# Tokens and vectors brought in on feature partitions, lambda vectors loaded behind the weights, small tiles padded

### What is the reference?

```python
D_MODEL = 1024
def first_block(x, meta_tokens, g_mix, ..., w_in_attn, ...):
    h = jnp.concatenate([meta, x], axis=1)            # 272 tokens
    for layer in range(DEPTH):                        # attention, then short convolution
        hn = rms_norm(h, g_mix[layer])
        h = h + mixer(hn, ...)                        # first: hn @ w_in_attn, fox and MLA heads
        h = h + sq_relu_mlp(rms_norm(h, g_mlp[layer]), ...)
    return h[:, N_META:]

def second_block(x, rel_bias, ...):                   # differential attention, then mLSTM
    lam = exp(sum(lq1 * lk1)) - exp(sum(lq2 * lk2)) + lambda_init
    bias = rel_table[t5_causal_bucket(dist)]          # as a product with a one-hot table
    ...
    return rmsnorm(h, final_norm)
```

### What does the change do?

The host passes the tokens with features on partitions (`h_in`), the vectors already turned beside the identity (`vecs`), and the bias table beside its one-hot table (`rel_in`). Tokens and the first weight group are loaded in halves. The first two blocks are multiplied half by half over the input parts, the product for the bias moves behind the third block, the sums of the norm behind the fourth. Blocks 4 and 5 get PSUM banks 6 and 7 (bank 0 to 3 as before). The lambda vectors are loaded behind the fourth group of weights. Splits of blocks 4 to 7 move ahead of the norm. Some tiles of a few columns are made 16 columns wide.

```diff
         D_KEYS = 6
...
         xh, xl, yh, yl = (x2, 0), (x2, T), (y2, 0), (y2, T)
-        ident, ones = sb("ident", [P, P]), sb("ones", [P, P])
-        vrow_a, vrow_b = sb("vrow_a", [na, P]), sb("vrow_b", [nb, P])
-        vec_a, vec_b = sb("vec_a", [P, na]), sb("vec_b", [P, nb])
-        eps = sb("eps", [P, 3])
+        ones, vecs = sb("ones", [P, P]), sb("vecs", [P, VECS])
+        ident, vec_a, vec_b = vecs[:, 0:P], vecs[:, P:P + na], vecs[:, P + na:P + na + nb]
+        eps = sb("eps", [P, 16])
         lnv, rstd, rstd2 = sb("lnv", [P, T]), sb("rstd", [P, T]), sb("rstd2", [P, T])
         sq, acc = sb("sq", [P, 2, T]), sb("acc", [P, T])
         act_r, act_s = sb("act_r", [P, 2, T]), sb("act_s", [P, 2, T])
         tmp = sb("tmp", [P, 2, T])
+        rel_rows = act_r[0:HEADS, :, :].rearrange("p a t -> p (a t)")[:, 0:3 * P]
         lam = sb("lam", [P, 12])
         rel_dram = nc.dram_tensor("rel_dram", (HEADS, 3 * P), F32, kind="Internal").ap()
...
         with ExitStack() as s:
-            x_tok, meta_tok = sb("x_tok", [P, TS, D], F32, s), sb("meta_tok", [N_META, D], F32, s)
-            onehot, rel = sb("onehot", [BUCKETS + 1, 3 * P], F32, s), sb("rel", [BUCKETS + 1, HEADS], F32, s)
-            rel_rows = sb("rel_rows", [HEADS, 3 * P], F32, s)
+            rel_in = sb("rel_in", [BUCKETS + 1, HEADS + 3 * P], F32, s)
+            rel, onehot = rel_in[:, 0:HEADS], rel_in[:, HEADS:HEADS + 3 * P]
...
-            bd, gqs = sb("bd", [P, P], F32, s), sb("gqs", [P, 4], F32, s)
+            bd, gqs = sb("bd", [P, P], F32, s), sb("gqs", [P, 16], F32, s)
...
-            d_rt = sb("d_rt", [P, TS], F32, s)
+            d_rt = sb("d_rt", [P, 16], F32, s)[:, 0:TS]
...
-            m_row, m_rt = sb("m_row", [P, ML_HEADS, 2, S], F32, s), sb("m_rt", [P, TS], F32, s)
+            m_row, m_rt = sb("m_row", [P, ML_HEADS, 2, S], F32, s), sb("m_rt", [P, 16], F32, s)[:, 0:TS]
...
+            if o in (4, 5):
+                return o + 2
...
-            sp.dma_start(x_tok[:, :, :], d["x"][0].rearrange("(a p) n -> p a n", p=P)).then_inc(Z["x_in"], 16)
-            sp.dma_start(meta_tok[:, :], d["meta_tokens"]).then_inc(Z["x_in"], 16)
-            sp.dma_start(vrow_a[:, :], d["v_rows_a"]).then_inc(Z["vec_in"], 16)
-            sp.dma_start(vrow_b[:, :], d["v_rows_b"]).then_inc(Z["vec_in"], 16)
+            for n in range(2):
+                ks = slice(n * KB // 2, (n + 1) * KB // 2)
+                sp.dma_start(h_parts[:, ks, :], d["h_in"][:, ks, :]).then_inc(Z[("x_in", "x_right")[n]], 16)
             half = HEADS * FOX // 2
             fq, fk, fv = (COL_FQ + n * HEADS * FOX for n in range(3))
-            linear("a_in", wa, [fq, fk])
+            for n in range(2):
+                ks = slice(n * KB // 2, (n + 1) * KB // 2)
+                sp.dma_start(std(raw[0][:, :])[:, ks, :], kpn(wa)[:, ks, fq:fq + 2 * P]).then_inc(raw_ready[0] if n else Z["w_half"], 16)
+            load(G["a_in"] + 1, kpn(wa)[:, :, fk:fk + 2 * P])
             load(G["a_flog"], kpn(wa)[:, :, COL_FLOG:COL_FLOG + HEADS], width=HEADS)
-            linear("a_rest", wa, [fv, fq + half, fk + half, fv + half, 4 * P, 2 * P, 0])
+            rest = [fv, fq + half, fk + half, fv + half, 4 * P, 2 * P, 0]
+            load(G["a_rest"], kpn(wa)[:, :, fv:fv + 2 * P])
+            for n, name in enumerate(("attn_lambda_q1_2", "attn_lambda_k1_2", "attn_lambda_q2_2", "attn_lambda_k2_2")):
+                sp.dma_start(lam_in[:, n, :], bass.AP(d[name].tensor, 0, [[0, P], [1, DV]])).then_inc(Z["lam_in_s"], 16)
+            for n in range(1, len(rest)):
+                load(G["a_rest"] + n, kpn(wa)[:, :, rest[n]:rest[n] + 2 * P])
...
-            act.dma_start(ident[:, :], d["c_ident"]).then_inc(Z["const_in"], 16)
-            act.dma_start(onehot[:, :], d["c_onehot"]).then_inc(Z["rel_in"], 16)
-            act.dma_start(rel[0:BUCKETS, :], d["rel_bias_2"]).then_inc(Z["rel_in"], 16)
-            for n, name in enumerate(("attn_lambda_q1_2", "attn_lambda_k1_2", "attn_lambda_q2_2", "attn_lambda_k2_2")):
-                act.dma_start(lam_in[:, n, :], bass.AP(d[name].tensor, 0, [[0, P], [1, DV]])).then_inc(Z["lam_in_s"], 16)
+            act.dma_start(vecs[:, 0:P + na + nb], d["vecs"]).then_inc(Z["const_in"], 16)
+            act.dma_start(rel_in[:, :], d["rel_in"]).then_inc(Z["rel_in"], 16)
+            def x_high(k):
+                act.wait_ge(Z["x_in" if k < KB // 2 else "x_right"], 16)
+                A(at(xh, k, FULL), at(h, k, FULL), ACT.Copy, scale=gain(0, k)).then_inc(Z["x_hi"], 1)
+            def x_square(k):
+                act.wait_ge(Z["acc_ready"], max(k, 1))
+                A(sq[:, k % 2, 0:T], at(h, k, FULL), ACT.Square).then_inc(Z["sq_ready"], 1)
+            def first_hi(b, half):
+                act.wait_ge(raw_ready[0] if half else Z["w_half"], 16)
+                A(half_view(part_view(whi, b), half), half_view(raw_view(b), half), ACT.Copy).then_inc(w_hi if half else Z["w_first"], 1)
+            act.wait_ge(Z["const_in"], 16)
+            for half, ks in enumerate((range(6), range(6, KB))):
+                for k in ks:
+                    x_high(k)
+                for b in range(2):
+                    first_hi(b, half)
             for k in range(KB):
-                residual(0, k, FULL, (Z["pro_ev"], N_PRO + k + 1))
-                if k == 2:
-                    split_hi(0)
-            for b in range(1, RING):
+                x_square(k)
+                if k in (1, 2):
+                    split_hi(1 + k)
+            for b in range(4, 8):
                 split_hi(b)
             act.wait_ge(Z["lam_dot"], 2)
             A(lam[:, 2:4], lam[:, 0:2], ACT.Exp).then_inc(Z["lam_exp"], 1)
-            act.dma_start(rel_dram, rel_rows[:, :]).then_inc(Z["rel_out"], 16)
-            act.wait_ge(Z["pro_t"], N_PRO + KB)
+            act.wait_ge(Z["rel_read"], 1)
+            act.dma_start(rel_dram, rel_rows).then_inc(Z["rel_out"], 16)
+            act.wait_ge(Z["rel_mm"], 1)
             act.dma_start(amask[:, :], d["c_mask"]).then_inc(Z["mask_in"], 16)
...
-                split_hi(B["a_in"] + j + RING)
+                if j >= 4:
+                    split_hi(B["a_in"] + j + RING)
...
                         A(at(ch, c, FULL), a_z(z_in(j))[:, 0:T], ACT.Copy, scale=g).then_inc(Z["c_hi"], 1)
+                        act.wait_ge(Z["rel_out"], 16)
                         A(LATENT_SQ[c], a_z(z_in(j))[:, 0:T], ACT.Square).then_inc(Z["c_sq"], 1)
...
-            V.memset(rel[BUCKETS:BUCKETS + 1, :], NEG).then_inc(Z["const_set"], 1)
             for n in range(2):
                 V.memset(tmp[:, n, :], 0.0).then_inc(Z["hid_ready"], 1)
-            dve.wait_ge(Z["pro_t"], 1)
-            V.tensor_copy(vec_a[:, :], PS[:, 0, 0:na]).then_inc(Z["pro_ev"], 1)
-            dve.wait_ge(Z["pro_t"], 2)
-            V.tensor_copy(vec_b[:, :], PS[:, 1, 0:nb]).then_inc(Z["pro_ev"], 1)
-            dve.wait_ge(Z["pro_t"], 3)
-            V.tensor_scalar(rel_rows[:, :], PS[0:HEADS, 2, 0:3 * P], float(DV) ** 0.5, None, ALU.mult).then_inc(Z["pro_ev"], 1)
-            for k in range(KB):
-                dve.wait_ge(Z["pro_t"], N_PRO + k + 1)
-                V.tensor_copy(at(h, k, FULL), PS[:, 4 + k % 4, 0:T]).then_inc(Z["pro_ev"], 1)
-                if k >= 1:
-                    low_part(0, k - 1, FULL)
-                if k == 3:
-                    split_lo(0)
-            low_part(0, KB - 1, FULL)
-            for b in range(1, RING):
+            def first_lo(b, half):
+                dve.wait_ge(w_hi if half else Z["w_first"], b + 1)
+                V.tensor_tensor(half_view(part_view(wlo, b), half), half_view(raw_view(b), half),
+                                f32(half_view(part_view(whi, b), half)), ALU.subtract).then_inc(w_lo if half else Z["w_first_lo"], 1)
+            for half, ks in enumerate((range(6), range(6, KB))):
+                for k in ks:
+                    low_part(0, k, FULL)
+                for b in range(2):
+                    first_lo(b, half)
+            split_lo(2)
+            split_lo(3)
+            dve.wait_ge(Z["rel_mm"], 1)
+            V.tensor_scalar(rel_rows, PS[0:HEADS, 5, 0:3 * P], float(DV) ** 0.5, None, ALU.mult).then_inc(Z["rel_read"], 1)
+            for b in range(4, 8):
                 split_lo(b)
             dve.wait_ge(Z["lam_in_s"], 64)
             for n in range(2):
                 V.tensor_tensor_reduce(out=lam_tmp[:, n, :], in0=lam_in[:, 2 * n, :], in1=lam_in[:, 2 * n + 1, :], scale=1.0,
@@ -1252,8 +1279,6 @@
...
-            dve.wait_ge(Z["pro_t"], N_PRO + KB)
-            dve.wait_ge(Z["rel_out"], 16)
...
                 a_read(j)
-                if j < A_LEAD - 1:
+                if 4 <= j < A_LEAD - 1:
                     split_lo(B["a_in"] + j + RING)
...
             sums(0, T)
-            pool.wait_ge(Z["pro_t"], N_PRO + KB)
             pool.wait_ge(Z["acc_ready"], 9)
+            pool.wait_ge(Z["rel_mm"], 1)
+            pool.wait_ge(Z["lam_dot"], 2)
```

(69 more changed lines are left out.)

### What does the profiler show before the change?

How to read it: one execution, slowest core, us unless ns; L and a number is a source line. 1 busy time by engine, 2 the same in 40 slices (tenths; PEclk the granted TensorE clock), 3 DMA queues, 4 the chain that set the end, 5 groups by cost and what they waited for, 6 DMA issues and landing times.

```text
span 1222.6 us, 23641 instructions
## 1 busy us (share of the span) xinstructions
PE 1205.4 (99%) x8096; PEld 1101.2 (90%) x8096; DVE 903.9 (74%) x1562; ACT 715.9 (59%) x1304; POOL 250.1 (20%) x260
## 2 busy tenths in 40 slices
PE   7999999999999999999999999999999999999997
PEld 5998999999999988888889998888889998888886
DVE  5788886555557988785569869776667988877764
ACT  4657756564444556664447876665445797666343
POOL 3000014220010114440011003442002811444000
PEclk9999999999999999999999999999999999999999
DMA  7514326655557556555556426656555644665550
GB/s 226 162 36 135 105 85 200 198 176 192 182 179 229 195 173 193 186 191 187 181 190 196 157 74 210 199 176 199 175 173 172 207 139 145 218 191 186 183 196 35
DMA packets 194922, 208.79 MB, mean 171 GB/s; under 512 B 6159, under 2 KB 183565, under 8 KB 194717
## 3 DMA queue, kind: packets, MB, share of 16 engines
q1 hardware_dynamic: 191861, 202.73, 52.0%
q10 hardware_dynamic: 2984, 5.06, 1.3%
HBM read 206.69 MB, written 2.64 MB: 171 GB/s over the span
## 4 chain that ended last, share of the span: by engine, by line
PE 88%; DVE 5%; ACT 4%; issue 2%; DMA 1%; ACTq 0%; DVEq 0%; SPq 0%
PE PS L1949 28%; PE PS L1950 14%; PE PS L1943 10%; PE PS L1944 10%; PE PS L1945 10%; PE PS L2526 2%; PE PS L2528 2%; PE PS L2527 2%; PE PS L2172 1%; PE PS L2194 1%; DVE wlo L1083 1%; PE PS L2128 1%; ACT whi L535 1%; PE PS L2290 1%; PE PS L2288 1%
## 5 line engine op out<-in xcount | busy, mean ns | idle before, releaser
L1083 DVE TENSOR_TENSOR wlo<-raw,whi 128x1024 fp32r<-128x1024 f32 x370 | 455.0, 1237 | 159.2 <-ACT whi L535 156.4
L535 ACT ACTIVATE whi<-raw 128x1024 fp32r<-128x1024 f32 x370 | 389.0, 1054 | 310.8 <-PE PS L1950 168.7
L1949 PE MATMUL PS<-x,whi 128*128 128x512 f32 x832 | 291.8, 395 | 0.2
L1950 PE MATMUL PS<-x,wlo 128*128 128x256 f32 x832 | 234.4, 282 | 0.0
L1943 PE MATMUL PS<-x,whi 128*128 128x258 f32 (+2 forms) x800 | 231.3, 289 | 1.1 <-DVE wlo L1083 1.1
L1944 PE MATMUL PS<-x,whi 128*128 128x258 f32 (+2 forms) x800 | 228.1, 285 | 0.0
L1945 PE MATMUL PS<-x,wlo 128*128 128x258 f32 (+2 forms) x800 | 227.0, 284 | 0.0
L1949 PEld LDWEIGHTS PS<-x,whi 128*128 128x128 f32 x832 | 156.3, 188 | 37.0 <-DVE x L1060 1.2
L1852 POOL TENSOR_TENSOR act_s<-act_r 128x256 f32<-128x256 f32 (+1 forms) x128 | 143.5, 1121 | 210.2 <-ACT act_r L597 149.2
L1949 PE MATMUL PS<-hid,whi 128*128 128x512 f32 x512 | 179.0, 396 | 0.2
L1832 POOL TENSOR_TENSOR acc<-acc,sq 128x256 f32<-128x256 f32 (+2 forms) x64 | 52.7, 823 | 587.8 <-ACT sq L579 249.2
(11 more groups left out here) (324 smaller groups left out, 2014.8 us busy)
## 6 DMA issues: line engine op xcount, KB each, us to landing
raw<-in_mlp_w SPq DMA_DIRECT2D x64, 1024.0 KB, 5.3
raw<-in_w_mlp_up SPq DMA_DIRECT2D x32, 1024.0 KB, 5.5
raw<-in_w_mlp_down SPq DMA_DIRECT2D x32, 1024.0 KB, 4.9
raw<-in_w_in_conv SPq DMA_DIRECT2D x12, 1024.0 KB, 5.2
raw<-in_attn_w_in SPq DMA_DIRECT2D x12, 1024.0 KB, 5.2
raw<-in_mlstm_w_in SPq DMA_DIRECT2D x12, 1024.0 KB, 5.4
raw<-in_w_in_attn SPq DMA_DIRECT2D x9, 1024.0 KB, 5.6
raw<-in_w_out_attn SPq DMA_DIRECT2D x4, 1024.0 KB, 5.3
```

The source lines that it names most:

```text
L535: A(part_view(whi, b), raw_view(b), ACT.Copy).then_inc(w_hi, 1)
L1083: V.tensor_tensor(part_view(wlo, b), raw_view(b), f32(part_view(whi, b)), ALU.subtract).then_inc(w_lo, 1)
L1949: mm(dst.rearrange("p (a t) -> p a t", a=2), std_cols(whi[b % RING], k), xs_both, start=first, stop=False)
L1950: return mm(dst[:, S:2 * S], std_cols(wlo[b % RING], k), xs_hi, start=False, stop=last)
```

### How long did it take before?

| | |
|---|---|
| median of 3 runs | 1226.66 us (1224.43 to 1226.83) |
| profiled execution: its own time | 1224.39 us |
| its span in the profile | 1222.6 us |
| TensorE products busy | 1205.4 us (99%) |
| VectorE busy | 903.9 us (74%) |
| ScalarE busy | 715.9 us (59%) |
| GpSimd busy | 250.1 us (20%) |
| DMA, mean over the span | 171 GB/s |

### What was expected?

TensorE was taken to bound the kernel: 7.5 us gained by the end of two blocks, less 0.7 us for the bias product and about 0.8 us at the seventh block, net about 6 us; predicted 1220.5 us, range 1217.5 to 1224.

### Faster or slower?

Run time stayed within half a per cent, down by 0.2%.

The changed kernel takes 1223.8 us (median of 15 runs, 1222.34 to 1224.47) against 1226.35 us for the kernel before in the same series (15 runs). The ratio is 0.998, with a 95% interval of 0.9973 to 0.9987: faster by 2.55 us, a good fifth of a per cent, where 6 us were forecast. The profiled execution took 1223.03 us, with a span of 1221.2 us.

The account below looks back on a forecast made before the run.

Parts of the forecast that it names:

- Halves let the first product start at about 10 us: Start-up: tokens landed at about 6.4 us, first half of the weights at about 8.2, then rounding half a block.
- TensorE bounds the start: Whole kernel: TensorE busy for 99% of the span, so what counts is how early its dense run of products begins.
- The first two blocks end near 17.7 us: Start-up: first products stay slow, yet two blocks end near 17.7 us instead of 25.2, 7.5 us gained.
- 0.7 us given back for the bias product: Start-up: the bias product now stands between weight blocks, which takes 0.7 us off the gain.
- The norm's sums land 4.4 us before the first read-out, so 0.8 us are lost at the seventh block: Seventh block: norm follows the fourth block, six banks fill before the first block is read out; about 0.8 us lost.
- From there everything moves as one: After the seventh block: the rest shifts by the net gain of about 6 us, since TensorE has no slack.
- A lasting backlog of read-outs and splits as the way to end slower: Five late read-outs and splits ahead of TensorE: 8.3 us lost against 6.8 gained, about 1228 us; chance of slower 0.04.
- Padding changes nothing: Small tiles made wider: expected to change nothing in the time.

### Why the prediction went wrong

The forecast was 6 us faster; measured was 2.55 us (ratio 0.998, 0.9973 to 0.9987). The side was right, the size less than half. And in the pair of profiles the start-up, of which the forecast was made, gives only 0.7 us of it; another 0.7 us come from a later stage that the prediction did not speak of, which is luck.

**Main cause.** The early start of TensorE ran into the chain behind the sums of the norm, which the change did not move forward: ScalarE and VectorE finish the norm, read blocks out of PSUM, split further ones and work on the forget gate before TensorE may start the second of the sums over heads (products of a block's squares with block-diagonal ones, from the sixth block on). In the profiles TensorE's first product starts 5.90 us earlier (10.10 against 16.00 us), but the norm's sums, now placed behind the fourth block, start at 25.83 us against 25.12, and the first block is read out of PSUM at 34.02 us against 29.71. The second sums over heads follow the first read-out by 6.3 us in all seven kernels with the change in them: as it is, and with each of six edits. In the kernel before they came 11.4 us behind it (29.71 and 41.07 us), and TensorE was the one that was late: ScalarE's step that they wait for had ended 0.99 us ahead of them, in the changed kernel 0.14 us. That chain, not TensorE, sets the end of the start-up: the second head sums at 40.34 against 41.07 us, a lead of 0.73 us of the 5.90 (it was 2.57 us at the first head sums, 35.04 against 37.61 us). In the runs an earlier or later read-out passed on in full:

| kernel | norm sums, us | first read-out, us | second head sums, us | read-out to head sums, us |
|---|---|---|---|---|
| changed | 25.83 | 34.02 | 40.34 | 6.32 |
| three table loads behind the norm | 24.66 | 32.87 | 39.19 | 6.32 |
| 18 idle products in the wait | 25.22 | 33.41 | 39.73 | 6.32 |
| ScalarE's other work behind the norm | 25.70 | 31.93 | 38.25 | 6.32 |
| the same, and GpSimd's constants set earlier | 24.71 | 30.02 | 36.33 | 6.31 |
| padding undone | 25.16 | 33.36 | 39.68 | 6.32 |
| hidden tile and those behind it moved by 32 bytes | 24.51 | 32.70 | 39.02 | 6.32 |

With ScalarE's lambda exponential, store and loads put behind the norm, the kernel took 1220.63 us, a ratio of 0.9964 (0.9951 to 0.9977) to the kernel before of its series, and with GpSimd's constants set earlier as well 1219.22 us, a ratio of 0.9956 (0.9942 to 0.997). That is 5.4 us below the kernel before, near the 6 us that the forecast had promised the change; in the profile 1.12 us of this kernel's lead on the changed one come from norm sums that started earlier, and not from the edits.

**The steps, one by one.**

- *Halves let the first product start at about 10 us.* Right: 10.10 us. *TensorE bounds the start* held only up to the norm's sums; behind them the chain above did.
- *The first two blocks end near 17.7 us.* Off by 1 us (their last product starts at 18.74 us): the slow products, 0.23 instead of 0.125 us apart, went on until 15.9 us, nearly 6 us long instead of about 3 us before (16.0 to 19.1 us), where TensorE had been at work with transposes since 7.81 us.
- *0.7 us given back for the bias product.* Right: 0.74 us.
- *The norm's sums land 4.4 us before the first read-out, so 0.8 us are lost at the seventh block.* This step failed. The 4.4 us were carried over from the kernel before, but the change put a block's split, and the lambda's dot products with it, behind the fourth block on the same engines, with the store and loads after them ahead of the norm. It measured 34.02 - 25.83 = 8.19 us, and TensorE waited 2.58 us. The 0.8 us were not worked out from the 4.4: behind its sums TensorE had work for 6.6 us (25.83 to 32.46 us) and the head sums start 1.0 us behind the read-out, so 4.4 us would have meant no wait. The sum also stopped at the first head sums; the second, 6.32 us behind the read-out, would have shown the rest.
- *From there everything moves as one.* Right up to 590 us: a lead of 0.6 us at 82 us and 0.7 us at 590 us.
- *A lasting backlog of read-outs and splits as the way to end slower.* A backlog came, the 6.32 us behind the first read-out, but it did not last: from the second head sums on the traces run parallel.
- *Padding changes nothing.* Wrong within this change: with the padding undone the kernel took 1228.56 us, ratio 1.003 (1.0019 to 1.004), slower than the kernel before. Part of it is the place of the tiles behind the small ones: with the MLP's hidden tile, and the output tiles behind it, moved by 32 bytes it took 1224.83 us, ratio 1.0002 (0.9992 to 1.0011), and the last stage's products went from 389 to 396 ns. The rest of that loss is not explained. Nothing shows that tile places took from the forecast's gain: the last stage has 389 ns in the kernel before and in the changed one.

**Two things that look like causes and are not the main one.** After the 2.58 us wait TensorE's granted clock falls to its lower level, 0.57 in the mean between 36 and 40 us. With 18 idle products in the wait it stayed at 1.00 (34 to 42 us), and TensorE then waited 1.58 us at the second head sums: the ratio stayed at 0.998. And the table loads: moved behind the norm by themselves, they left 8.21 us between norm sums and read-out, because VectorE's TENSOR_SCALAR, a short step of the norm, then ran into GpSimd's memset and took 1.80 us.

That step took 0.30 us in the kernel before, where no memset ran beside it, 0.48 to 0.49 where one was about to end, and 1.23 and 1.80 us where it began under one, ending about 0.16 us behind it both times. The Trainium skill, page "SBUF — State Buffer", section "Who interferes with whom", says that `tensor_scalar` can take the port pair that VectorE shares with GpSimd, and that whoever comes second is blocked for the other's whole instruction. The traces agree: 1.80 us beside a memset of 1.91 us, 0.30 us without. The norm's TENSOR_TENSOR steps kept their 0.44 us beside the same memsets.

**What stays open.** The lead behind the start (0.7 us in one pair of profiles) and the lead of the down stage (0.7 us) make 1.4 us; the medians differ by 2.55. Part of this may be the start itself: three kernels with the same program up to there (changed, padding undone, hidden tile moved) have norm sums at 25.83, 25.16 and 24.51 us, by when the products became fast, and so second head sums 0.73 to 2.05 us ahead of the kernel before. The kernel before itself had medians of 1226.35, 1224.88 and 1224.61 us in three series, and its profiled executions took 1224.39 and 1224.46 us; the changed kernel was timed in the first series only. So about 1.1 us of the measured gain are not in this pair of profiles, and their cause is not shown. Why one down stage runs at 399 ns a product in two profiles of the kernel before and in the run with ScalarE's and GpSimd's work both moved, and at 394 in the changed kernel, isn't known; that run has the changed kernel's tiles at the same places.

### What carries over to other kernels?

An earlier start is worth only what the next join lets through: find the first point where the early engine needs another chain (here the norm's read-out and the head sums behind it), and time that chain by what the change puts in front of it, not by its length before. A wait filled with idle work shows whether the slow clock after it costs anything; here it did not, as the next wait took it all. And look at what an idle engine such as GpSimd is doing beside a short step on the chain, as it can hold that step for the whole of its own instruction.

### What did the runs show of the hardware?

- Products were 0.23 us apart at first and 0.125 us later, and the change-over was not fixed: with the first product at 10.0 to 10.1 us in each, the last slow one started at 15.68, 14.28 and 12.85 us in three kernels with the same program up to there. The granted clock reads 1.00 in this first slow stretch (10 to 16 us), so the spacing tells it and that column does not.
- After waits of 2.54 to 2.58 us TensorE's granted clock fell, to 0.57 to 0.64 in the mean of a stretch of 4 us behind them (four kernels); after waits of 1.54 to 1.60 us it stayed at 1.00 (three).
- A tile moved by 32 bytes, with the output tiles behind it, cost 2.3 us of the last stage: 389 to 396 ns a product with the tile as the stationary operand. The stages that stream the same tile took no longer.
